# Splitting a head's 160 small decay-level matmuls into two runs instead of four, with operand buffers of their own

### What is the reference?

```python
def hybrid_layer(...):
    ...
    proj = h @ w_in                      # (640, 2048) @ (2048, 9216)
    rq, rk, rv, rg, hq, hf_f, hf_b, hi, hg = jnp.split(proj, 9, axis=-1)
    ...
    out = jnp.concatenate([o_r, o_h], axis=-1).astype(x.dtype) @ w_out

def hgrn2_scan(q, k, v, log_f, s0):      # once per direction, chunk by chunk
    ...
        b = jnp.cumsum(lfc, axis=-2)
        diff = b[:, :, :, None, :] - b[:, :, None, :, :]
        decay = jnp.exp(jnp.where(causal, diff, -jnp.inf))
        scores = jnp.einsum('bhid,bhjd,bhijd->bhij', qc, kc, decay)
        o = (jnp.einsum('bhij,bhjv->bhiv', scores, vc)
             + jnp.einsum('bhid,bhdv->bhiv', qc * jnp.exp(b), s))
        s = (jnp.exp(b_last[:, :, 0, :])[..., None] * s
             + jnp.einsum('bhjd,bhjv->bhdv', kc * jnp.exp(b_last - b), vc))
```

### Which lines change?

For heads 0 to 6 the eight products run in two runs, four products each (80 small matmuls, 160 entries in the trace), after chunks 5 and 8. Each level in a run has operands of its own in buffers that are free at that time (`decayed`). Levels 2 to 6, whose blocks are at most 32 tokens, write their 32-column scores packed side by side, and VectorE spreads them under the masks (`place_packed`); the diagonal and levels 0 and 1 share one bank and are copied together. Some waits and one load of old states move later. TensorE gets 51 two-column products on a matrix of ones in the front, ahead of the sums of squares, and three of the eight chunk-update products of each of heads 0 to 6 become two products of 64 columns each. The last head keeps its order.

```diff
...
 WARM = 11
+ALIGNED, HALVED = 51, 3
...
 LEVELS = 7
+DIFFERENCES = {4: (1, 2), 5: (3, 4), 6: (5,), 7: (6,)}
+OWN_DECAYS = {4: (1,), 5: (2,), 6: (3, 4), 7: (5,), 8: (6,)}
+SCORED, EARLY_PRODUCTS = (5, 8), 4
+PACKED, PACK = 2, TILES * QUAD
...
+        decayed = {0: XE[:, 0], 1: KL, 2: halves(area[:, XE0 - T:XE0 + 5 * T])[:, :, 0:T], 3: halves(area[:, RET1:RET1 + 2 * T]),
+                   4: halves(area[:, KTL0:KTL0 + 2 * T]), 5: halves(area[:, KTL0 + 2 * T:KTL0 + 4 * T]), 6: XE[:, 0]}
...
+        def level_queries(following, level):
 
             if following is None:
-                return ps[:, BB if product <= 2 else DD, 0:P]
-            return ps[:, DD, P:2 * P] if product < 4 else ps[:, DD, product % 2 * P:(product % 2 + 1) * P]
-
-        def scores_bank(following, product):
-
-            return C if following is not None and product in (5, 7) else A
+                return XE[:, level % 2, 0, :]
+            return decayed[level][:, 0, :]
+
+        def level_keys(following, level):
+
+            if following is None:
+                return XE[:, level % 2, 1, :]
+            return decayed[level][:, 1, :]
+
+        def packed_scores(level):
+
+            if level in (PACKED, LEVELS - 1):
+                first = P if level == PACKED else P + PACK
+                return ps[:, DD, first:first + PACK]
+            return ps[:, C, (level - PACKED - 1) * PACK:(level - PACKED) * PACK]
...
-                if n == 6 and h is not None:
+                if n == 14 and h is not None:
                     if prev is None:
...
-                    if due(pe_ro, h - 1):
-                        sp.wait_ge(pe_ro.sem, pe_ro.at(h - 1))
+                    if due(pe_level, h - 1):
+                        sp.wait_ge(pe_level.sem, pe_level.at(h - 1))
...
-                if prev is not None and n in (4, 6, 8):
-                    decays(prev, n - 3)
-                    decays(prev, n - 2)
+                if prev is not None:
+                    for level in DIFFERENCES.get(n, ()):
+                        decays(prev, h, level)
...
-            def differences(h, level):
+            def differences(h, following, level):
...
-                if due(pe_level, h, level):
+                if following is not None and level:
+                    dve.wait_ge(pe_hu.sem, pe_hu.at(h))
+                    if level == LEVELS - 1:
+                        dve.wait_ge(pe_level.sem, pe_level.at(h, EARLY_PRODUCTS))
+                elif due(pe_level, h, level):
                     dve.wait_ge(pe_level.sem, pe_level.at(h, level))
...
-            def place(h, following, product):
...
+            def place_packed(h, levels):
+
+                quads = hsT.rearrange("p (t b n) -> p t b n", t=TILES, n=QUAD)
+                for level in levels:
+                    placed = h_sT.at(h, level)
+                    if not isinstance(h, int):
+                        placed = dve.to_reg(placed)
+                    dve.wait_ge(masks_in.sem, masks_in.at(0))
+                    dve.wait_ge(h_sT.sem, placed)
+                    where = mask(level).rearrange("p (b n) -> p b n", n=QUAD).unsqueeze(1).broadcast_to([P, TILES, P // QUAD, QUAD])
+                    scores = packed_scores(level).rearrange("p (t n) -> p t n", n=QUAD).unsqueeze(2).broadcast_to([P, TILES, P // QUAD, QUAD])
+                    v.copy_predicated(quads, where, scores).then_inc(h_sT.sem, 1)
+
+            def place_early(h):
+
+                dve.wait_ge(pe_level.sem, pe_level.at(h, EARLY_PRODUCTS))
+                v.tensor_copy(tiles(hsT[:, P:T]), tiles(ps[:, A, :])).then_inc(h_sT.sem, 1)
+                v.tensor_copy(hsT[:, 0:P], ps[:, DD, 0:P]).then_inc(h_sT.sem, 1)
+                place_packed(h, range(PACKED, EARLY_PRODUCTS - 1))
+
+            def place_late(h):
+
+                scored = pe_level.at(h)
...
+                dve.wait_ge(masks_in.sem, masks_in.at(0))
+                dve.wait_ge(pe_level.sem, scored)
+                place_packed(h, range(EARLY_PRODUCTS - 1, LEVELS))
...
-                    if n == 4:
-                        place(prev, h, 0)
-                    if n in (4, 6, 8):
-                        differences(prev, n - 3)
-                        differences(prev, n - 2)
-                    if n == 6:
-                        place(prev, h, n - 4)
-                    if n == 8 or n == 10:
-                        place(prev, h, n - 4)
-                        place(prev, h, n - 3)
-                    if 4 <= n < 3 + LEVELS:
-                        own_decay(prev, n - 3)
+                    for level in DIFFERENCES.get(n, ()):
+                        differences(prev, h, level)
+                    for level in OWN_DECAYS.get(n, ()):
+                        own_decay(prev, h, level)
+                    if n == SCORED[0] + 1:
+                        place_early(prev)
+                    if n == SCORED[1] + 1:
+                        place_late(prev)
...
-                    if due(pe_ro, h - 1):
-                        pool.wait_ge(pe_ro.sem, pe_ro.at(h - 1))
+                    if due(pe_level, h - 1):
+                        pool.wait_ge(pe_level.sem, pe_level.at(h - 1))
...
             i.then_inc(pe_warm.sem, 1)
             pe.wait_ge(con_start.sem, con_start.at(0))
             idle(2)
+            for _ in range(ALIGNED):
+                mm(ps[:, 0, 0:2], ones, ones[:, 0:2], start=True, stop=True)
             for j in range(SUMS):
...
             def gate_reduced(h):
 
                 b = gate_block(h)
+                pe.wait_ge(h_S.sem, h_S.at(h))
+                pe.wait_ge(h_state.sem, h_state.at(h))
                 pe.wait_ge(g_step.sem, g_step.at(b))
...
                 for i, t in enumerate((0, 1, 2, 3)):
-                    mm(ps[:, C, tile_cols(i)], kltok[:, i, :], htok[:, t, :], start=True, stop=True)
+                    parts = 2 if h < LAST and i < HALVED else 1
+                    for j in range(parts):
+                        at, values = slice(i * P + j * P // parts, i * P + (j + 1) * P // parts), slice(j * P // parts, (j + 1) * P // parts)
+                        mm(ps[:, C, at], kltok[:, i, :], htok[:, t, values], start=True, stop=True)
                 for i, t in enumerate((0, 2, 3, 4)):
                     ins = mm(ps[:, DD, tile_cols(i)], kltok[:, 4 + i, :], htok[:, t, :], start=True, stop=True)
                 ins.then_inc(pe_hu.sem, 1)
 
-            def level_scores(h, following, product):
+            def packed_tile_scores(out, keys, queries):
+
+                for c_ in range(4):
+                    rows = slice(c_ * QUAD, (c_ + 1) * QUAD)
+                    i = mm(out[rows], keys[:, rows], queries[:, rows], start=True, stop=True)
+                return i
+
+            def run_scores(h, following, levels):
+
+                for level in levels:
+                    pe.wait_ge(la.sem, la.at(h, level + 2))
+                    pe.wait_ge(lq.sem, lq.at(h, level + 1))
+                    q, keys = level_queries(following, level), level_keys(following, level)
+                    for t in range(TILES):
+                        if level < PACKED:
+                            i = tile_scores(level, ps[:, A, tile_cols(t - 1)] if t else ps[:, DD, 0:P], keys[:, tile_cols(t)], q[:, tile_cols(t)])
+                        else:
+                            i = packed_tile_scores(packed_scores(level)[:, t * QUAD:(t + 1) * QUAD], keys[:, tile_cols(t)], q[:, tile_cols(t)])
+                    i.then_inc(pe_level.sem, 1)
+
+            def early_scores(h, following):
+
+                pe.wait_ge(r_scaled.sem, r_scaled.at(h))
+                pe.wait_ge(h_S.sem, h_S.at(h))
+                pe.wait_ge(h_state.sem, h_state.at(h))
+                pe.wait_ge(h_query.sem, h_query.at(h))
+                pe.wait_ge(la.sem, la.at(h, 1))
+                for t in range(TILES):
+                    i = tile_scores(LEVELS, ps[:, A, tile_cols(t - 1)] if t else ps[:, DD, 0:P], XE[:, 1, 1, tile_cols(t)], hq[:, tile_cols(t)])
+                i.then_inc(pe_level.sem, 1)
+                run_scores(h, following, range(EARLY_PRODUCTS - 1))
+
+            def late_scores(h, following):
+
+                if 0 <= gate_block(h) < GATE_BLOCKS:
...
-                    if n == 3:
-                        level_scores(prev, h, 0)
-                        level_scores(prev, h, 1)
-                    if n in (5, 7, 9):
-                        level_scores(prev, h, n - 3)
-                        if n == 5 and 0 <= gate_block(prev) < GATE_BLOCKS:
+                    if n == SCORED[0]:
+                        if 0 <= gate_block(prev) < GATE_BLOCKS:
                             gate_reduced(prev)
-                        level_scores(prev, h, n - 2)
+                        early_scores(prev, h)
+                    if n == SCORED[1]:
+                        late_scores(prev, h)
                     if n == 11:
...
```

(167 more changed lines are left out.)

9 lines of the change are left out of this document (4 added, 5 removed).

### What did one profiled run look like?

How to read it: one execution, slowest core, us unless ns; L and a number is a source line. 1 busy time by engine, 2 the same in 40 slices (tenths; PEclk the granted TensorE clock), 3 DMA queues, 4 the chain that set the end, 5 groups by cost and what they waited for, 6 DMA issues and landing times.

```text
span 1400.9 us, 24706 instructions
## 1 busy us (share of the span) xinstructions
PE 1384.3 (99%) x10042; PEld 1166.2 (83%) x10042; DVE 1001.1 (71%) x1330; ACT 483.5 (35%) x842; POOL 367.9 (26%) x292
## 2 busy tenths in 40 slices
PE   7999999999999999999999999999999999999997
PEld 5788898889888988898889888988898888888886
DVE  5655676667689888988888888877676768532345
ACT  4323243233333333342334333333333344221234
POOL 0000114311532153215321532153206225201220
PEclk9999999999999999999999999999999999999999
DMA  9995443435354535444444444433433357182235
GB/s 388 418 393 184 118 126 71 117 73 140 86 169 114 168 96 175 111 154 119 160 116 140 122 159 126 130 97 106 113 98 85 105 155 274 52 306 94 90 106 210
DMA packets 207735, 212.40 MB, mean 152 GB/s; under 512 B 144256, under 2 KB 156816, under 8 KB 202768
## 3 DMA queue, kind: packets, MB, share of 16 engines
q1 hardware_dynamic: 207600, 210.89, 47.8%
q10 hardware_dynamic: 32, 0.02, 0.0%
HBM read 182.27 MB, written 24.40 MB: 148 GB/s over the span
## 4 chain that ended last, share of the span: by engine, by line
PE 96%; DMA 2%; DVE 1%; SPq 0%; issue 0%; ACT 0%; DVEq 0%; ACTq 0%
PE ps L2130 10%; PE ps L2132 10%; PE ps L2131 10%; PE ps L1968 9%; PE ps L1970 8%; PE ps L1969 8%; PE ps L1944 8%; PE ps L2314 5%; PE ps L2316 5%; PE ps L2315 5%; DMA area<-in_w_mod 2%; PE ps L2147 2%; PE ps L1975 2%; PE ps L1976 2%; PE ps L1977 2%; PE ps L1934 2%
## 5 line engine op out<-in xcount | busy, mean ns | idle before, releaser
L1202 DVE TENSOR_TENSOR w_lo<-area,w_hi 128x1024 fp32r<-128x1024 f32 x143 | 190.4, 1331 | 208.0 <-ACT w_hi L730 207.9
L730 ACT ACTIVATE w_hi<-area 128x1024 fp32r<-128x1024 f32 x143 | 151.5, 1059 | 485.9 <-PE ps L2132 255.7
L2130 PE MATMUL ps<-w_hi,hT_hi 128*128 128x512 f32 x640 | 250.6, 392 | 0.0
L2131 PE MATMUL ps<-w_lo,hT_hi 128*128 128x512 f32 x640 | 249.2, 389 | 0.0
L2132 PE MATMUL ps<-w_hi,hT_lo 128*128 128x512 f32 x640 | 249.1, 389 | 0.0
L1968 PE MATMUL ps<-hT_hi,w_hi 128*128 128x512 f32 x512 | 204.9, 400 | 0.5 <-DVE hT_lo L1262 0.4
L1970 PE MATMUL ps<-hT_hi,w_lo 128*128 128x512 f32 x512 | 199.8, 390 | 0.0
L1969 PE MATMUL ps<-hT_lo,w_hi 128*128 128x512 f32 x512 | 199.8, 390 | 0.0
L2132 PEld LDWEIGHTS ps<-w_hi,hT_lo 128*128 128x128 f32 x640 | 120.2, 188 | 25.2
L2131 PEld LDWEIGHTS ps<-w_lo,hT_hi 128*128 128x128 f32 x640 | 120.2, 188 | 24.6
L2130 PEld LDWEIGHTS ps<-w_hi,hT_hi 128*128 128x128 f32 x640 | 120.2, 188 | 24.6
(11 more groups left out here) (282 smaller groups left out, 2429.1 us busy)
## 6 DMA issues: line engine op xcount, KB each, us to landing
area<-in_w_in SPq DMA_DIRECT2D x144, 512.0 KB, 4.4
area<-in_w_mod SPq DMA_DIRECT2D x26, 1024.0 KB, 12.1
area<-in_w_out SPq DMA_DIRECT2D x38, 512.0 KB, 3.7
gate_raw<-in_w_gate SPq DMA_DIRECT2D x32, 512.0 KB, 4.2
gate_raw<-in_w_mod SPq DMA_DIRECT2D x6, 1024.0 KB, 12.3
o_hi_scratch<-area SPq DMA_DIRECT2D x56, 80.0 KB, 2.4
o_lo_scratch<-area SPq DMA_DIRECT2D x56, 80.0 KB, 2.4
hT_hi<-o_hi_scratch SPq DMA_DIRECT2D x14, 320.0 KB, 7.1
```

The lines of the kernel that those rows point to most:

```text
L730: act.activation(split_weights(h, n)[0], raw[:, n % 3, :], ACT.Copy).then_inc(wt_hi.sem, 1)
L1202: v.tensor_tensor(lo, raw[:, n % 3, :], hi.bitcast(F32), ALU.subtract).then_inc(wt_lo.sem, 1)
L2130: mm(out, hT_hi[:, k, tile_cols(t)], w_hi[:, n % 2, w], start=k == 0, stop=False)
L2131: mm(out, hT_hi[:, k, tile_cols(t)], w_lo[:, n % 2, w], start=False, stop=False)
```

### How long did it take before?

| what | value |
|---|---|
| measured time, median of 3 runs | 1402.41 us (1401.89 to 1403.04) |
| profiled execution: its own time, its span | 1402.7 us, 1400.9 us |
| granted TensorE clock, mean of the span | 0.998 |
| TensorE (PE) busy | 1384.3 us, 99% |
| its weight loads (PEld) | 1166.2 us, 83% |
| VectorE (DVE), ScalarE (ACT), GpSimd (POOL) busy | 1001.1, 483.5 and 367.9 us |
| share of PE in the chain that ended last | 96% |
| all waits of PE for another engine or a transfer after its first matmul, whole span | 7.8 us, of it 7.1 us in the first 27 us |
| idle time of PE ahead of the first sum of squares (L2020, starts at 8.18 us) | 0.59 us |
| distance between starts of wide products in the trunk | 0.23 us |
| small level matmuls (L2147), entries in the trace | 2560, mostly in runs of 80 (40 matmuls) in heads 0 to 6 |

### Faster or slower?

Change in run time: +1.5%.

The changed kernel takes 1423.9 us (1422.1 to 1424.7) against 1402.4 us before: slower, ratio 1.015 with a 95% interval of 1.014 to 1.0161. The profiled execution spans 1422.8 us, 21.9 us more.

A forecast was written before the change was run, and what follows sets the result against it. TensorE was taken to bound the kernel: transitions -2.8 to -3.5 us, halved updates +2.1 us and the front +1.0 us sum to about zero, so 1402.0 us, no change, range 1398.5 to 1406.5 us.

The forecast's parts named there:

- The front: Ahead of the sums of squares: the 51 two-column products meet idle time and add 1.0 us, up to 4 us possible.
- the price of an entry: In the front: each of the 102 two-column entries takes 0.03 to 0.08 us, a guess, 3 to 8 us together.
- the slack: In the front: the sums of squares after the two-column products have slack later and catch up in part; no separate size.
- The transitions: Heads 0 to 6: four runs become two, 14 fewer at 0.2 us, saving 2.8 us, up to 3.5 us.
- The halved updates: Chunk updates of heads 0 to 6: each of 21 halved ones costs 0.10 us more, adding 2.1 us.
- The named danger, starvation for instructions: In the 14 longer runs: TensorE starves 0.5 us in each, giving about 1409 us; no chance of its own.
- The other engines: Whole kernel: they are off the path and later placing should keep them there; no size given.

### Why was the prediction wrong, and what costs the time?

The prediction was no change, 1402.0 us in a range of 1398.5 to 1406.5 us; the time is 1423.9 us, 1.5% slower. The main cause is the 51 two-column idle products in the front. Added alone to the kernel before, they made it 1424.5 us, 22.0 us slower; taken out of the changed kernel, they gave back 16.2 us, and as cheap ones (32 weight columns instead of 128) 20.8 us.

- **The front, taken as 1.0 us, at most 4 us; it was 22.3 us.** This step failed, in three parts. First, the price of an entry (a float32 matmul makes two in the trace): 0.03 to 0.08 us was guessed from a product of 64 columns whose two starts took 0.16 us in all. In that pair only the first entry is followed early, after 0.06 us; the second costs 0.11 us. In a row, an entry on 128 x 128 weights costs 0.11 us at full clock with 2, 64 or 128 columns alike. So 102 entries take 11.4 us with the clock at full speed, and not 3 to 8 us. The Trainium skill, page "TensorE: Matmul & The Clock Gate", section "LDWEIGHTS (loading the stationary operand)", puts a weight load at columns / 1.2 in ns, from which 107 ns for 128 columns is an estimate. At full clock the trace agrees, 0.11 us an entry; at half clock it was 0.21 us, and there the measurement decides. Second, the clock: the granted clock fell from 1.0 to 0.5 (2.4 to 1.2 GHz) 2 us into the idle products, while the profile counts TensorE 100% busy, and stayed there for 24 us. With 128 columns in each of the same 51 products the clock stayed at 1.0 through them, they took 11.4 us instead of 19.9 us and the kernel 1412.7 us. Third, the slack: the prediction let the sums of squares catch up. They form a chain with ScalarE's squares, which share four buffers, and on to the first projection; VectorE is at work almost without a pause from the last sum to it, and in the kernel before its operand was done at 27.7 us and TensorE took it at 27.9 us. Of the 19.4 us by which the first sum was late nothing was caught up (the first projection was 20.3 us late). TensorE waited 2.9 us for that projection, the clock fell in this wait, and the second stretch at half clock cost 2 us more. The three profiled executions with that wait (two-column products in either kernel, 128-column ones in the changed kernel) all show a second stretch.
- **The transitions, taken as 2.8 to 3.5 us saved; it was 4.8 us.** The mechanism was right: a run costs its switches to small matmuls and back, and two runs fewer a head save them. The size was low: the eight wide distances behind a run take 0.15 us more than elsewhere, so a run less is worth 0.2 + 0.15 us. With the two long runs alone, without idle products and halved updates, each undisturbed head gained 0.7 us.
- **The halved updates, taken as 2.1 us; it was 4.7 us.** The same misreading of the 64-column pair as in the front: an entry of 64 columns takes 0.11 us in a row, as one of 128, and so a halved update costs a whole one more (0.22 us, not 0.10 us). That eats the gain of the transitions.
- **The named danger, starvation for instructions, was real but not what moved the time.** The changed kernel has none. Without the idle products, head 0's two runs of 160 entries stop for 1.96 and 1.76 us near their ends with no engine to wait for, and the kernel takes 1407.7 us although the front is back where it was. What fits this: instructions come about 255 entries at a time, a long run has 320 with its weight loads and uses them up in 1.7 to 1.9 us, and the stopped runs went on about 2.4 us after a transfer of the instruction queue had begun. Putting 51 cheap products in the front took the stops away (1403.1 us), so the number of entries ahead decides; that a late transfer is the mechanism is inferred from its times. Leaving the halves out then put stops into head 5 in the one execution that was profiled (1401.7 us in the median). So the idle products do take the stops out of the runs, which is worth some 4 us here, and cost 22.3 us for it.
- **The other engines stayed off the path**, as forecast: behind 60 us TensorE waits for VectorE twice, 0.3 us each, as before (0.4 and 0.3 us).

With these sizes the sum is 22.3 - 4.8 + 4.7 = 22.2 us, against 21.9 us on the spans. Transitions and halved updates together were forecast at -0.7 to -1.4 us and came to -0.1 us. That is near, but by luck: both were taken too small, and the two errors offset each other.

What stays open: where exactly in the stream a transfer must fall to stop a run. The stopped and the other runs both have a transfer beginning in or just ahead of them, and no kernel here was made to find the limit. Why the clock falls under two-column entries, when 128-column ones at the same distance hold it, is open as well. The best median that was measured, the two long runs with cheap idle products and whole updates, is 1401.7 us and can't be told from before.

### What carries over to other kernels?

Filler on TensorE with few columns costs what its weights cost: on 128 x 128 weights 0.11 us an entry whether it has 2 or 128 columns, on 32 weight columns, in turn into the four quarters of the array, 10 ns with 2 or 32 columns. It isn't the weights alone with more columns: 64 of the front's modulation entries, 32 weight columns and 128 columns, take 1.9 us, 0.03 us each. So give filler few weight columns or real width, and put it only where the timeline shows idle time longer than the filler. Take the price of an entry from the distance of starts over many in a row, at the granted clock of that stretch, and not from one pair. "Busy" says nothing of the clock; read the granted clock of the stretch after adding narrow matmuls. A gain in transitions of a few us can be undone by two stops for instructions in long bursts of tiny matmuls, so after every change of the instruction count look for "issue" waits inside the bursts, and compare the profiled execution's own time with the median before reading the one from the other.

### What did the hardware show that was not expected?

- The granted clock fell to 0.5 under back-to-back two-column entries (100% busy) and stayed there for 24 us, in both kernels that have them; it didn't fall under back-to-back 128-column entries on the same weights.
- A float32 entry on 128 x 128 weights takes 0.11 us at full clock with 2, 64 or 128 columns, and 0.21 us at half clock with 2; on 128 x 32 weights, in turn into the four quarters, it takes about 10 ns with 2 or 32 columns.
- Two runs of 160 small entries stopped for 1.96 and 1.76 us with no engine to wait for; 102 more entries 230 us earlier took both stops away.
